# First group of a fused decoder layer: one tile passes all sixteen expert-key sets before the other, and eight sets are loaded a second time

## The chip, the cores and the metric

The kernel runs on one core of a Trainium2 chip. The metric is the device time of one execution in microseconds (us). TensorE (PE) multiplies matrices, VectorE (DVE), ScalarE (ACT) and GpSimd (POOL) compute, SyncE (SP) issues plain DMAs, and POOL also issues the gathers (indirect DMAs).

## The reference, cut to what matters

One decoder layer for 1024 prompt tokens and 64 sample tokens, D_MODEL 1024, all float32:

```
q, c, kr, u_pool, gates = mixer_projections(rmsnorm(x), ...)      # one projection, latent attention, pooling
h = x + (sigmoid(g1) * attn_branch + sigmoid(g2) * pool_branch) @ w_out
y = h + peer(rmsnorm(h))

def peer(xn):                                  # per token
    q = (xn @ peer_w_q) as (8 heads, 2 halves, 128)
    s = q . peer_keys                          # 8 x 2 lists of 128 scores
    top 16 of each half -> 256 sums -> best 16 of 16384 experts, softmax gate
    a = gelu(xn . peer_u[expert])              # 128 rows of u per token, 4 KB each
    return sum(gate * a * peer_v[expert])      # 128 rows of v per token, 4 KB each
```

## The kernel before, in words

The prompt is eight tiles of 128 tokens in three groups of 2, 3 and 3 tiles (`GROUPS_OF`). A group goes through projection, heads, attention, merge, output projection, second norm, and last through the 16 **peer sets** (`w_peer[j]`, 576 KB each: a query projection of 8 x 128 columns and one list of keys). The scores of a set go to DRAM in the layout of **units**: a unit is 128 (token, head) rows, 32 tokens by 4 heads, and 8 units make a tile. DVE finds a unit's best 16 experts in four steps (`top_eight`, `top_sixteen`, `pairs`, `experts`), ACT does its softmax.

The rest is one long stream, written slot by slot (`Experts`). A slot is a **gather place** k, 0 to 1087: POOL gathers 128 rows of `peer_u` (512 KB) into a ring of 10 buffers, DVE takes the dot product (L1990), and `LAG` = 20 places later POOL gathers 128 rows of `peer_v` into a ring of 12, which PE multiplies by diagonal weights (L1945, four gathers at a time). Every 16 dots, ACT does a tanh (L1970), DVE the weights (L2012) and ACT the diagonals (L2026).

Each engine has one program. Group 0 is written ahead of the stream on every engine but POOL. The work of groups 1 and 2, of the paged attention and of the sample tokens is woven into the stream by a plan: `Plan.piece` gives each piece a slot from its estimated us and a `rate` of us per slot, and `main.to(slot)` writes the stream's own instructions up to that slot first. `paced` raises the rate from 2.4 in steps of 0.05 until group 1 ends by slot 228 (its limits are `half_at` <= 210 and `done_at` <= 252). Before: group 1 has base 4 and rate 2.40, its first piece `sum_x` at slot 5, its first chunk at 9.2 and its end at 228. Group 2 has base 230 and rate 2.70.

In group 0 (`g.first`) the sets have room of their own (`p_item`): sets 0 to 6 lie in the ring of the u gathers (`u_at`), sets 7 to 15 in that of the v gathers (`spare`). POOL's place 0 therefore waits for `sets_used` (the semaphore `k_done`, one step each) to reach 2H = 16, and place 10, where the first 12 v gathers stand, for 3H = 24. The order in which PE takes sets and tiles is `g.steps`: (set, first tile, end tile), 24 steps. Tile 0 takes sets 0 to 7, tile 1 sets 0 to 7, then both tiles together sets 8 to 15 (256 columns). The units 0 to 3 (sets 0 to 7 of tile 0) are routed by DVE at once, from SBUF; all others are read back from DRAM.

A step on PE is L1220 (8 matmuls), ACT's copy L1442, PE's key product L1198, ACT's score copy L1464. SP stores the scores of two steps by four DMAs (`store_scores`, L767). Group 1 then begins on ACT with two squares (L1245), which wait until all of group 0's steps are done; PE sums them (L843), ACT takes the root (L1250), DVE the reciprocal (L1499) and the scaled rows (L1507), and PE starts chunk 0 (L887; eleven chunks of 8 matmuls, each recorded as two).

Of the kernel before, what the change touches and what calls it, by code (L numbers as in the profile page):

```python
# [9 lines left out]
ACT = mybir.ActivationFunctionType  # L10
# [4 lines left out]
P = 128  # L15
# [70 lines left out]
def build(nc, I, O):  # L86
    with ExitStack() as ctx:
# [16 lines left out]
        for i, tiles in enumerate(GROUPS_OF):  # L104
            groups.append(paced(i, tile, tiles, base))
            base, tile = groups[-1].done_at + (2 if i else 4), tile + tiles
        assert ex.end + GROUP_WORDS <= HALO, (ex.end, HALO)
# [142 lines left out]
def steps_before(i):  # L250

    return 16 * i + (H if i else 0)


def stores_before(i):

    return 16 * i


def peers_before(r, i):  # L260

    return 16 * (6, 5, 5)[r] * i


class Group:


    def __init__(self, i, tile0, tiles, base, rate):
# [5 lines left out]
        if self.first:  # L274
            self.steps = [(j, 0, 1) for j in range(H)] + [(j, 1, tiles) for j in range(H)] + [(j, 0, tiles) for j in range(H, 2 * H)]
        else:
            self.steps = [(j, 0, tiles) for j in range(2 * H)]
# [51 lines left out]
class Prompt:  # L329
# [428 lines left out]
    def store_scores(self, sp, g, x):  # L758
# [5 lines left out]
        for q in range(4):  # L764
            dst = by_unit[g.tile0 + lo:g.tile0 + hi, 4 * m + q, 32 * i:32 * i + 32, :].rearrange("t p c -> p t c")
            src = self.score_rows(g, x % 2)[32 * q:32 * q + 32, 0:hi - lo]
            sp.dma_start(dst, src.rearrange("p t s k -> p t (s k)")).then_inc(self.stored[x % 2], 16)  # L767

    def keep_first(self, main, g, following):

        sp, env = main.to(0), self.env
        for t in range(g.tiles):
# [5 lines left out]
            if t == 0:  # L778
                sp.wait_ge(self.rows_stored, 32)
                for j in range(4):  # L780
                    for i in range(4):
                        sp.dma_start(self.ex.xrep[j][32 * i:32 * i + 32, :], env["xn2_dram"][32 * j:32 * j + 32, :]).then_inc(self.ex.x0_in, 16)
        self.begin(main, following)
        for x in range(4, 12):
            self.store_scores(sp, g, x)
# [401 lines left out]
    def pe_scores(self, main, g):  # L1187
        t, ps = self.nc.tensor, self.ps
        xn2T = self.xn2T(g)

        def keys(pe, e):
            j, lo, hi = g.steps[e]
# [4 lines left out]
            for q in range(lo, hi):  # L1197
                last = t.matmul(ps[:, self.key_bank(g, e), q * P:(q + 1) * P], self.qb(g, e % 2)[:, q * P:(q + 1) * P], self.p_item(g, j)[:, 8, :],  # L1198
                                start=True, stop=True)
            last.then_inc(self.k_done, 1)  # L1200

        for e, (j, lo, hi) in enumerate(g.steps):
            n = g.sets0 + e
            pe = main.to(g.at(f"s{e}"))
            if g.first and e == 6:
                self.turn_rows(pe, g, 1)
            if g.first and e in (0, 8):
                pe.wait_ge(self.tp_out, 1 if e == 0 else 2)
# [6 lines left out]
            elif e == 0:  # L1215
                for r in range(3):
                    pe.wait_ge(self.p_in[r], 16 * (6, 5, 5)[r])
            for k in range(KD):
                pe = main.to(g.at(f"s{e}", k / (KD + 1)))
                last = t.matmul(ps[:, 2 + e % 2, lo * P:hi * P], self.p_item(g, j)[:, k, :], xn2T[:, k, lo * P:hi * P], start=k == 0, stop=k == KD - 1)  # L1220
            last.then_inc(self.q_done, 1)
# [210 lines left out]
    def act_scores(self, main, g):  # L1432
        s, ps = self.nc.scalar, self.ps
        for e, (j, lo, hi) in enumerate(g.steps):
# [8 lines left out]
            if g.first and e:  # L1443
                self.copy_scores(act, g, e - 1)
            if g.first and e in (13, 16, 18, 20):
                self.rt.softmax(act, (13, 16, 18, 20).index(e))
        if g.first:
            self.copy_scores(act, g, len(g.steps) - 1)

    def copy_scores(self, act, g, e):  # L1450
# [8 lines left out]
        else:  # L1459
            if e in (H, 2 * H):  # L1460
                act.wait_ge(self.rows_stored, 32 if e == H else 64)
            if e % 2 == 0 and x >= 6:
                act.wait_ge(self.stored[x % 2], 64 * (x // 2 - 2))
            last = s.activation(self.score_rows(g, x % 2)[:, 0:hi - lo, e % 2, :], src.rearrange("p (t k) -> p t k", t=hi - lo), ACT.Copy)  # L1464
        last.then_inc(self.k_out, 1)
# [343 lines left out]
class Experts:  # L1809
# [69 lines left out]
    def pool(self, pool):  # L1879
        for k in range(SLOTS):  # L1880
            if k < NU:
                col = self.column(*self.place(k))
                if k == 0:
                    pool.wait_ge(self.sets_used, 2 * H)
                if col % TOPK == 0:
# [894 lines left out]
```

## Time and profile before

| what | us |
|---|---|
| median of 3 runs | 3688.28 (3687.95 to 3689.2) |
| the profiled execution | 3697.77 |
| its span in the trace | 3695.9 |
| mean granted PE clock | 0.891 |

Busy shares of the span: PE 81%, DVE 70%, POOL 66%, ACT 33%. The span is the time from the first to the last recorded instruction. A share of DMA is that of the core's 16 DMA engines that were busy. An engine's idle time counts only where something later waits for it.

### The profile page before, as it was taken

How to read it: one execution, taken by the hardware profiler on the slowest of the kernel's cores; microseconds unless marked ns; L12 is line 12 of the kernel's file. 1: busy time of each engine (PE TensorE's matmuls, PEld its weight loads, DVE VectorE, ACT ScalarE, POOL GpSimd, SP SyncE). 2: the span in 40 equal slices, each digit the busy share in tenths (PEclk: the TensorE clock that was granted, in tenths of full speed). 3: DMA queues.
4: the chain of work that ended last, by engine and by line, in shares of the span. 5: the costliest groups of instructions: out<-in, count | busy, mean ns of one | idle time of the engine just before them, and what ended most of it. 6: DMA issues, size and time to landing. Idle time of an engine off the chain costs nothing.

```text
span 3695.9 us, 45397 instructions
## 1 busy us (share of the span) xinstructions
PE 2976.7 (81%) x13427; PEld 1554.4 (42%) x13427; DVE 2570.4 (70%) x6328; ACT 1202.4 (33%) x3037; POOL 2448.7 (66%) x2196
## 2 busy tenths in 40 slices
PE   8998868986889789988578888888889988556345
PEld 5775334443443454444234444444445554223001
DVE  3327887664488876565688888888888887654653
ACT  2222223211134332220255445544455455210100
POOL 0005667765676667676677877777777776776776
PEclk9999978998999889999799999999999999776568
DMA  7558999999999999999999999999999999999999
GB/s 233 138 190 303 381 349 371 413 413 414 400 390 412 367 345 411 413 413 414 366 386 398 379 383 404 380 376 400 386 401 404 405 404 398 373 411 409 409 400 363
DMA packets 435383, 1386.33 MB, mean 375 GB/s; under 512 B 60794, under 2 KB 118107, under 8 KB 430595
## 3 DMA queue, kind: packets, MB, share of 16 engines
q0 software_dynamic: 313344, 1140.99, 78.8%
q1 hardware_dynamic: 121794, 242.44, 18.3%
q8 instruction: 110, 1.80, 0.2%
q14 instruction: 135, 1.10, 0.1%
HBM read 1353.65 MB, written 29.59 MB: 374 GB/s over the span
## 4 chain that ended last, share of the span: by engine, by line
PE 37%; DMA 20%; DVE 16%; POOL 11%; issue 7%; ACT 4%; DVEq 4%; SPq 1%; ACTq 0%; POOLq 0%
DMA arena<-in_peer_v,arena 12%; POOL arena L1870 11%; PE ps L1945 7%; PE ps L2198 5%; DVE arena L1990 5%; PE ps L887 4%; PE ps L1220 4%; PE ps L1127 3%; DMA arena<-in_w_peer 2%; DMA arena<-in_peer_u,arena 2%; PE ps L2229 2%; DVE arena L2357 2%; PE ps L828 1%; PE ps L1135 1%; DMA arena<-s_dram 1%
## 5 line engine op out<-in xcount | busy, mean ns | idle before, releaser
L1870 POOL DMA_INDIRECT arena<-in_peer_u,arena x1088 | 1226.1, 1127 | 644.9 <-issue 326.4
L1990 DVE CUSTOM_DVE_ANT_0 arena<-arena 128x1024 f32<-128x1024 f32 x1088 | 1317.8, 1222 | 435.7 <-DMA arena<-in_peer_u,arena 409.9
L1870 POOL DMA_INDIRECT arena<-in_peer_v,arena x1088 | 1221.1, 1122 | 571.6 <-issue 296.6
L1945 PE MATMUL ps<-arena 128*32 128x512 f32 x4352 | 666.3, 699 | 309.6 <-DMA arena<-in_peer_v,arena 304.6
L2198 PE MATMUL ps<-arena 128*128 128x512 f32 x1056 | 535.5, 631 | 16.3 <-ACT arena L2294 14.3
L1945 PEld LDWEIGHTS ps<-arena 128*32 128x32 f32 x4352 | 140.5, 120 | 676.7 <-issue 652.6
L2026 ACT ACTIVATE arena<-const,arena 128x32 f32<-128x32 f32 x1088 | 237.7, 308 | 154.1 <-DVE arena L2012 153.8
L1220 PE MATMUL ps<-arena 128*128 128x384 f32 (+2 forms) x896 | 247.9, 429 | 44.8 <-DMA arena<-in_w_peer 44.7
L2294 ACT ACTIVATE arena<-ps 128x512 f32<-128x512 f32 x264 | 157.8, 598 | 384.7 <-PE ps L2198 380.5
L2198 PEld LDWEIGHTS ps<-arena 128*128 128x128 f32 x1056 | 189.5, 200 | 184.9 <-issue 171.5
L2357 DVE TENSOR_REDUCE arena<-arena 128x8 f32<-128x512 f32 x264 | 180.6, 684 | 84.3 <-ACT arena L2294 72.4
L2206 PEld LDWEIGHTS ps<-arena 128*128 128x128 f32 x1056 | 163.2, 195 | 134.4 <-issue 130.5
L1220 PEld LDWEIGHTS ps<-arena 128*128 128x128 f32 x896 | 153.2, 197 | 130.9 <-issue 76.4
L2229 PE MATMUL ps<-arena 128*64 128x257 f32 x528 | 148.3, 431 | 72.7 <-ACT arena L2314 72.7
L887 PE MATMUL ps<-arena 128*128 128x384 f32 (+1 forms) x528 | 171.3, 483 | 19.6 <-DVE arena L1507 10.4
L1127 PE MATMUL ps<-arena 128*128 128x384 f32 x512 | 173.3, 492 | 1.4 <-ACT arena L1386 1.4
L2281 ACT ACTIVATE arena<-ps 128x256 f32<-128x256 f32 (+1 forms) x264 | 107.2, 406 | 205.4 <-PE ps L2184 146.7
L2206 PE MATMUL ps<-arena 128*128 128x64 f32 x1056 | 149.2, 264 | 0.0
L887 PEld LDWEIGHTS ps<-arena 128*128 128x128 f32 x528 | 102.8, 197 | 89.3 <-issue 33.2
L1959 ACT ACTIVATE arena<-arena 32x1024 f32<-32x1024 f32 x120 | 126.4, 1053 | 33.1 <-DVE arena L1990 31.3
L1970 ACT ACTIVATE arena<-arena 128x16 f32<-128x16 f32 x68 | 14.4, 212 | 355.4 <-DVEq L2002 355.4
L1127 PEld LDWEIGHTS ps<-arena 128*128 128x128 f32 x512 | 96.4, 191 | 79.4 <-issue 14.9
(242 smaller groups left out, 3815.4 us busy)
## 6 DMA issues: line engine op xcount, KB each, us to landing
arena<-in_w_peer SPq DMA_DIRECT2D x64, 576.0 KB, 7.4
arena<-in_cache SPq DMA_DIRECT2D x256, 144.0 KB, 6.5
arena<-in_w_merge SPq DMA_DIRECT2D x16, 1536.0 KB, 9.4
arena<-in_peer_u,arena POOLq DMA_INDIRECT x1088, 11.5
arena<-in_peer_v,arena POOLq DMA_INDIRECT x1088, 11.3
arena<-in_w_front SPq DMA_DIRECT2D x33, 512.0 KB, 6.9
arena<-in_w_merge SPq DMA_DIRECT2D x16, 1024.0 KB, 9.2
arena<-in_w_out SPq DMA_DIRECT2D x24, 512.0 KB, 8.2
```

Of the source, the lines that this page charges most:

```text
L887: last = t.matmul(bank, w[:, k, :], x[:, k, :], start=k == 0, stop=k == KD - 1)
L1127: last = t.matmul(ps[:, 2 + 2 * (d % 2) + a, 0:T], ring[:, a * KD + k, :], xnT[:, k, 0:T], start=k == 0, stop=k == KD - 1)
L1220: last = t.matmul(ps[:, 2 + e % 2, lo * P:hi * P], self.p_item(g, j)[:, k, :], xn2T[:, k, lo * P:hi * P], start=k == 0, stop=k == KD - 1)
L1870: self.nc.gpsimd.indirect_dma_start(out=ring[:, slot, :], out_offset=None, in_=self.I[table], in_offset=bass.IndirectOffsetOnAxis(ap=self. ...
L1945: mm = self.nc.tensor.matmul(self.acc[32 * j:32 * j + 32, n, :], self.diag[:, (q0 + j) // 16 % DIAGS, (q0 + j) % 16, :], self.v_ring[:, (q ...
L1990: self.nc.vector.tensor_tensor_reduce(out=u, in0=u, in1=self.xrep[jg % self.XBUF], scale=1.0, scalar=0.0, op0=ALU.mult, op1=ALU.add, accum ...
L2026: last = self.nc.scalar.activation(self.diag[:, c % DIAGS, e, :], self.C["stack"], ACT.Copy, scale=self.wt[:, c % 2, col:col + 1])
L2198: last = t.matmul(self.key, self.cTp[:, j % 2, k * P:(k + 1) * P], self.wuk[:, k, :], start=k == 0, stop=k == 1)
L2206: last = t.matmul(out, self.cTp[:, j % 2, k * P:(k + 1) * P], self.qlat[:, k, b * NS:b * NS + NS], start=j + k == 0, stop=False)
L2229: last = self.nc.tensor.matmul(self.acc_ps[0:NS, 0:KL + 1], self.scs[gi % 2][:, j, :], self.source(j, par)[:, 0:KL + 1], start=j == 0, sto ...
L2294: self.nc.scalar.activation(self.sqp[:, j % 2, :], self.key, ACT.Square).then_inc(self.ksq_done, 1)
L2357: self.nc.vector.tensor_reduce(out=self.ssn[:, j, :], in_=self.sqp[:, j % 2, :].rearrange("p (h d) -> p h d", h=H), axis=AX, op=ALU.add).t ...
```

## The change

Tile 0 now takes all 16 sets (steps 0 to 15), then tile 1 takes sets 8 to 15 (16 to 23) from where they lie, and then sets 0 to 7 (24 to 31) from the three buffers of `p_ring`, into which SP loads them a second time (`load_again`). The u ring is thus free after 8 steps and the v ring after 24 of now 32. All steps of group 0 are of one tile. Counts of sets, stores and loads (`steps_before`, `stores_before`, `peers_before`) follow, as do the steps of ACT after which the softmax of units 1 to 3 stands (17, 21, 25 for 16, 18, 20). Group 1 is planned from base 8: `paced` gives it rate 2.45, `sum_x` at slot 9, the first chunk at 13.2, and the same end at slot 228. Group 2's plan (base 230, rate 2.70) and all later ones are the same as before.

```diff
@@ build
-            base, tile = groups[-1].done_at + (2 if i else 4), tile + tiles
+            base, tile = groups[-1].done_at + (2 if i else 8), tile + tiles
@@ Group
-            self.steps = [(j, 0, 1) for j in range(H)] + [(j, 1, tiles) for j in range(H)] + [(j, 0, tiles) for j in range(H, 2 * H)]
+            self.steps = [(j, 0, 1) for j in range(2 * H)] + [(j, 1, 2) for j in range(H, 2 * H)] + [(j, 1, 2) for j in range(H)]
@@ Prompt
+    def load_again(self, sp, j):
+
+        sp.dma_start(self.p_ring(j % 3), self.I["w_peer"][j]).then_inc(self.p_in[j % 3], 16)
+
@@ keep_first
+        sp.wait_ge(self.q_done, 1)
+        for j in range(3):
+            self.load_again(sp, j)
         self.begin(main, following)
-        for x in range(4, 12):
+        for x in range(4, 16):
+            for again, step in {12: [(3, 25)], 13: [(4, 26), (5, 27)], 14: [(6, 28), (7, 29)]}.get(x, []):
+                sp.wait_ge(self.k_done, step)
+                self.load_again(sp, again)
             self.store_scores(sp, g, x)
@@ pe_scores
+            elif e >= 3 * H:
+                pe.wait_ge(self.p_in[j % 3], 16 * ((6, 5, 5)[j % 3] + j // 3 + 1))
@@ act_scores
-            if g.first and e in (13, 16, 18, 20):
-                self.rt.softmax(act, (13, 16, 18, 20).index(e))
+            if g.first and e in (13, 17, 21, 25):
+                self.rt.softmax(act, (13, 17, 21, 25).index(e))
@@ pool
                 if k == 0:
-                    pool.wait_ge(self.sets_used, 2 * H)
+                    pool.wait_ge(self.sets_used, H)
```

On SP, at the end of group 0, there stood before (L767 are stores of scores, `in_w_front` is the weight of group 1's chunks):

```order
L564 DMA arena<-in_xT 128x8x384
L582 DMA arena<-in_w_front 128x1024 x3
L568 DMA arena<-in_cos 128x384
L568 DMA arena<-in_sin 128x384
L767 DMA s_dram<-arena 32x256 x16
L767 DMA s_dram<-arena 32x2x256 x16
L582 DMA arena<-in_w_front 128x1024
L1737 DMA arena<-s_dram 128x256
```

There stands now:

```order
L771 DMA arena<-in_w_peer 128x1152 x3
L564 DMA arena<-in_xT 128x8x384
L582 DMA arena<-in_w_front 128x1024 x3
L568 DMA arena<-in_cos 128x384
L568 DMA arena<-in_sin 128x384
L767 DMA s_dram<-arena 32x256 x32
L771 DMA arena<-in_w_peer 128x1152
L767 DMA s_dram<-arena 32x256 x4
L771 DMA arena<-in_w_peer 128x1152 x2
L767 DMA s_dram<-arena 32x256 x4
L771 DMA arena<-in_w_peer 128x1152 x2
L767 DMA s_dram<-arena 32x256 x8
```

Three of the eight repeated loads (L771) stand ahead of group 1's first loads and five between stores, and 48 stores stand for 32.

On PE, from group 0's last set to the second batch of v rows (L1945 before, L1961 now), there stood before:

```order
L1220 MATMUL ps<-arena 128x256 x8
L1198 MATMUL ps<-arena 128x128 x4
L843 MATMUL ps<-arena,const 128x384 x8
L887 MATMUL ps<-arena 128x384 x32
L843 MATMUL ps<-arena,const 128x384 x3
L887 MATMUL ps<-arena 128x384 x18
L1945 MATMUL ps<-arena 32x512 x8
L887 MATMUL ps<-arena 128x384 x6
```

and now:

```order
L1236 MATMUL ps<-arena 128x128 x8
L1212 MATMUL ps<-arena 128x128 x2
L853 MATMUL ps<-arena,const 128x384 x8
L897 MATMUL ps<-arena 128x384 x32
L853 MATMUL ps<-arena,const 128x384 x3
L897 MATMUL ps<-arena 128x384 x5
L1961 MATMUL ps<-arena 32x512 x8
L897 MATMUL ps<-arena 128x384 x14
```

The last set is of 128 columns, and 37 chunk matmuls instead of 50 stand ahead of the first batch of v rows. On DVE, 13 dot products instead of 9 stand ahead of group 1's reciprocal (L1499), by the same plan.

## Rows read from the trace of the kernel before

**Rows 1.** The page: DMA share in 40 slices, and the gathers' queue.

```profile
DMA  7558999999999999999999999999999999999999
q0 software_dynamic: 313344, 1140.99, 78.8%
```

**Rows 2.** Stretches: length, busy PE PEld DVE ACT POOL, granted clock, DMA share, GB/s.

```profile
250.00:276.00 26.00, 26.00 (x236) 26.00 (x235) 8.35 (x35) 14.95 (x51) 0.00 (x0) 1.00 0.45 163
276.00:295.00 19.00, 19.00 (x102) 17.06 (x101) 16.65 (x70) 4.15 (x14) 8.14 (x9) 1.00 0.64 213
295.00:310.00 15.00, 13.95 (x74) 12.20 (x72) 13.64 (x44) 4.23 (x12) 2.47 (x3) 1.00 0.46 152
310.00:340.00 30.00, 23.46 (x66) 13.32 (x67) 15.11 (x25) 7.14 (x9) 23.91 (x21) 0.94 0.90 317
340.00:440.00 100.00, 88.16 (x303) 40.38 (x301) 86.69 (x215) 28.90 (x73) 68.73 (x62) 0.91 1.01 400
```

**Rows 3.** The same for later stretches of group 1.

```profile
440.00:460.00 20.00, 15.36 (x59) 6.14 (x60) 17.43 (x43) 6.76 (x26) 9.03 (x9) 0.83 0.89 328
500.00:520.00 20.00, 16.35 (x86) 8.52 (x86) 12.69 (x33) 9.06 (x32) 10.36 (x10) 0.80 0.74 256
620.00:1000.00 380.00, 316.34 (x1228) 158.21 (x1227) 204.64 (x463) 67.88 (x182) 252.62 (x230) 0.92 1.02 411
```

**Rows 4.** POOL's waits, 340 to 1000 us: total us, times, longest.

```profile
POOL arena L1870 <- PE ps L1945: 98.0, 29, 18.5
```

**Rows 5.** POOL's gathers in order of time: start, us, xcount, [idle before <-releaser].

```profile
281.22 1.07 POOL L1870 DMA_INDIRECT arena<-in_peer_u,arena  x1 [280.76 <-PE ps L1198]
309.25 1.59 POOL L1870 DMA_INDIRECT arena<-in_peer_v,arena  x1 [12.22 <-PE ps L1198]
328.74 0.94 POOL L1870 DMA_INDIRECT arena<-in_peer_u,arena  x1 [0.30 <-issue]
```

**Rows 6.** PE in order of time, group 0's steps to the first v batch.

```profile
275.09 1.95 PE L1220 MATMUL ps<-arena 128*128 128x128 f32 x16
277.10 3.62 PE L1220 MATMUL ps<-arena 128*128 128x256 f32 x16
300.27 3.62 PE L1220 MATMUL ps<-arena 128*128 128x256 f32 x16
304.18 3.62 PE L1220 MATMUL ps<-arena 128*128 128x256 f32 x16
322.20 22.57 PE L887 MATMUL ps<-arena 128*128 128x384 f32 x64 [4.05 <-DVE arena L1507]
349.34 4.21 PE L843 MATMUL ps<-arena,const 128*128 128x384 f32 x6 [4.57 <-ACT arena L1259]
365.52 1.92 PE L1945 MATMUL ps<-arena 128*32 128x512 f32 x16
```

**Rows 7.** ACT and DVE in order of time, same stretch.

```profile
290.75 0.31 ACT L1743 ACTIVATE arena<-arena 128x16 f32<-128x16 f32 x1 [1.59 <-DVEq L1782]
300.19 0.31 ACT L1743 ACTIVATE arena<-arena 128x16 f32<-128x16 f32 x1 [3.23 <-DVEq L1782]
309.30 1.48 ACT L1245 ACTIVATE arena<-arena 128x1536 f32<-128x1536 f32 x1
304.22 1.22 DVE L1990 CUSTOM_DVE_ANT_0 arena<-arena 128x1024 f32<-128x1024 f32 x1 [0.23 <-issue]
318.80 2.55 DVE L1499 RECIPROCAL arena<-arena 128x384 f32<-128x384 f32 x1 [4.18 <-ACT arena L1250]
336.62 1.23 DVE L1990 CUSTOM_DVE_ANT_0 arena<-arena 128x1024 f32<-128x1024 f32 x1 [9.71 <-DMA arena<-in_peer_u,arena]
346.88 1.22 DVE L1990 CUSTOM_DVE_ANT_0 arena<-arena 128x1024 f32<-128x1024 f32 x1 [0.82 <-DMA arena<-in_peer_u,arena]
```

**Rows 8.** Loads of peer sets (`in_w_peer`, 64 of 576 KB), whole kernel, issue to landing.

```profile
DMA to landing us min/median/max: 3.3/7.4/23.5
```

**Rows 9.** SP's stores of scores: duration ns min/median/max, first and last start.

```profile
L767 SPq DMA_DIRECT2D s_dram<-arena x96: 302/429/919, 267.6 to 1769.0; - x96
```

More of the change, by code:

```diff
@@ L250, in steps_before, with stores_before @@
 def steps_before(i):
+    return 16 * i + (16 if i else 0)
+def stores_before(i):
     return 16 * i + (H if i else 0)
-def stores_before(i):
-    return 16 * i
 def peers_before(r, i):
-    return 16 * (6, 5, 5)[r] * i
+    return 16 * ((6, 5, 5)[r] * i + ((3, 3, 2)[r] if i else 0))
 class Group:
@@ L1189, in pe_scores, with item @@
         xn2T = self.xn2T(g)
+        def item(e):
+            j = g.steps[e][0]
+            return self.p_ring(j % 3) if g.first and e >= 3 * H else self.p_item(g, j)
         def keys(pe, e):
@@ L1197, in keys @@
             for q in range(lo, hi):
-                last = t.matmul(ps[:, self.key_bank(g, e), q * P:(q + 1) * P], self.qb(g, e % 2)[:, q * P:(q + 1) * P], self.p_item(g, j)[:, 8, :],
+                last = t.matmul(ps[:, self.key_bank(g, e), q * P:(q + 1) * P], self.qb(g, e % 2)[:, q * P:(q + 1) * P], item(e)[:, 8, :],
                                 start=True, stop=True)
@@ L1206, in pe_scores @@
                 self.turn_rows(pe, g, 1)
-            if g.first and e in (0, 8):
+            if g.first and e in (0, 2 * H):
                 pe.wait_ge(self.tp_out, 1 if e == 0 else 2)
@@ L1217, in pe_scores @@
                     pe.wait_ge(self.p_in[r], 16 * (6, 5, 5)[r])
+            elif e >= 3 * H:
+                pe.wait_ge(self.p_in[j % 3], 16 * ((6, 5, 5)[j % 3] + j // 3 + 1))
             for k in range(KD):
                 pe = main.to(g.at(f"s{e}", k / (KD + 1)))
-                last = t.matmul(ps[:, 2 + e % 2, lo * P:hi * P], self.p_item(g, j)[:, k, :], xn2T[:, k, lo * P:hi * P], start=k == 0, stop=k == KD - 1)
+                last = t.matmul(ps[:, 2 + e % 2, lo * P:hi * P], item(e)[:, k, :], xn2T[:, k, lo * P:hi * P], start=k == 0, stop=k == KD - 1)
             last.then_inc(self.q_done, 1)
@@ L1459, in copy_scores @@
         else:
-            if e in (H, 2 * H):
-                act.wait_ge(self.rows_stored, 32 if e == H else 64)
+            if e == H:
+                act.wait_ge(self.rows_stored, 32)
             if e % 2 == 0 and x >= 6:
                 act.wait_ge(self.stored[x % 2], 64 * (x // 2 - 2))
-            last = s.activation(self.score_rows(g, x % 2)[:, 0:hi - lo, e % 2, :], src.rearrange("p (t k) -> p t k", t=hi - lo), ACT.Copy)
+            last = s.activation(self.score_rows(g, x % 2)[:, 0, e % 2, :], src, ACT.Copy)
         last.then_inc(self.k_out, 1)
```

## The prediction

> **What bounds the kernel now.** I read the page first: from the fourth slice of forty on, the DMA engines are nine tenths busy or more, and the gathers alone take 78.8% of them [rows 1]. From 620 to 1000 us the share is 1.02 at 411 GB/s [rows 3]: there the kernel takes as long as its bytes take. At that rate a gather of 512 KB costs 1.28 us of DMA and a peer set of 576 KB (589,824 bytes) 1.44 us. So a change of group 0 can save only DMA time that is idle ahead of such a stretch, and has to pay for each byte it adds.
>
> The windows show where DMA is idle. 250 to 276 us: 55% of 26 us, 14.3 us. 276 to 295: 6.8 us. 295 to 310: 8.1 us. 310 to 340: 3.0 us. Together 32.2 us, and from 340 to 440 nothing (share 1.01) [rows 2]. Later in group 1 there are two more holes, 2.2 us and 5.2 us [rows 3].
>
> The timelines show why. POOL's first gather waits for PE until 281.22, the first v gather until 309.25, and the u gathers go on at 328.74, since the twelve v gathers take 19.5 us to issue [rows 5]. DVE takes its first dot product at 304.22, after the routing of units 0 to 3 [rows 7]. Its reciprocal for group 1 starts at 318.80, at the end of a chain that begins with ACT's squares at 309.30 [rows 7] and ends with PE's chunk 0 at 322.20 [rows 6]. PE reaches the first batch of v rows at 365.52 [rows 6]. From there on PE is what POOL waits for most: 98.0 us in 29 waits between 340 and 1000 us [rows 4].
>
> **The change, part by part.**
>
> *PE in group 0.* A step of one tile comes every 277.10 - 275.09 = 2.01 us, one of two tiles every 304.18 - 300.27 = 3.91 us [rows 6]. Sixteen narrow steps for eight wide ones: 8 x (4.02 - 3.91) = +0.9 us if nothing waits.
>
> *First gathers.* The wait for 8 sets ends ahead of unit 0's routing. The trace shows that routing's end only by the softmax and its pace (unit 2's at 290.75, unit 3's at 300.19, so 9.4 us a unit [rows 7]), so unit 0 is ready at about 276 and POOL starts 5 us sooner. Worth nothing to DVE: its first dot product stays at 304.22, behind the same four routings. It moves four gathers into idle DMA, no more.
>
> *V gathers.* Step 24 starts at 277.10 + 8 x 2.01 = 293.2, the key product of step 23 is done at about 295.3, and the v gathers start at 295.5 for 309.25: 13.7 us sooner. With the same 19.5 us for the twelve, place 10 is issued at 315.0 for 328.74. POOL's own lead is thus 13.7 us.
>
> *The repeated loads.* Three are issued at about 249 and land in the first hole. The other five are a chain through SP. Load 3 waits for step 24 (297.3) and is issued at 297.5. With the median landing of 7.4 us [rows 8] it is there at 304.9, and step 27 runs then; without the wait it would have run at 299.2. Load 4 stands behind the stores of steps 24 and 25, whose score copy stands on ACT behind unit 3's softmax (300.19): stores from 301.3, four of 0.43 us [rows 9], load 4 at 303.0, there at 310.4. Step 28 ends at 312.4 with its key product of step 27; copy and stores take until 314.8; load 6 lands at 322.2. Load 5 (307.2 to 314.6) and load 7 (317.0 to 324.4) lie beside it. Step 31 runs from 324.4 to 326.4. ACT's squares follow a step's end by 309.30 - 307.80 = 1.5 us before, less one 0.3 us key pair now: 327.6. That is 18.3 us later than 309.30. Three landings stand in a row here, so each us of landing counts three times. The stores behind them have no reader until unit 4 is routed at slot 16, later than this.
>
> *Group 1's start.* Squares to chunk 0 took 12.9 us (309.30 to 322.20), so chunk 0 starts at 340.5. On DVE 13 dot products now stand ahead of the reciprocal, not 9; the last of them have their data by 327 (place 12 issued at 317.5, plus the 7.9 us from 328.74 [rows 5] to place 10's dot product at 336.62 [rows 7], plus 1.2), so the reciprocal is at 337.1 and place 13 is held until 342. POOL's ring of ten then stops it at place 22, about 331 to 342. Here most of the 13.7 us lead goes: the dot product of place 15 ended at 348.1 before [rows 7], and ends at about 347.5 now.
>
> *PE to the first v batch.* 64 recorded chunk matmuls took 22.57 us, 0.353 each [rows 6]. Now 37 matmuls, 74 records, 26.1 us, and a sum of 6 records, 2.1 us at the same pace, stand ahead of the batch: 340.5 + 28.2 = 368.7, for 365.52: +3.2 us. Before, 100 records stood there, and PE stood idle 4.57 us for ACT at 349.34 [rows 6], whose copies were behind the tanh of place 15. Now the tanh is ahead of all copies, and I cost that wait at zero. From here PE does the chunks in 2% fewer slots (rate 2.45 for 2.40), which keeps it late by 2 to 5 us until about slot 50.
>
> *The account of DMA.* Added: 8 x 1.44 = 11.5 us. Idle left: of 14.3 us the first three loads take 4.3, leaving 10.0; the 6.8 us from 276 to 295 stay, since the same gathers are held by the routing. From 295 to 367 the work is 37 gathers (47.4 us), five loads (7.2), three chunk weights of 512 KB (3.8) and some 8.5 us of stores and small loads (what is busy there before, 33.9 us, less 18 gathers and two chunk weights): 66.9 of 72 us, 5.1 idle. Sum 21.9 for 32.2: 10.3 saved, 11.5 paid, +1.2 us. If that last stretch were full it would be -3.9; if nothing were saved, +11.5.
>
> *Sum.* The account of bytes says +1.2 (-3.9 to +11.5), PE's chain says +3.2 (2 to 5). The later of two limits holds, and both do in turn until slot 228; I take +3. The base of 8 only splits where group 1 begins; from slot 230 both programs are the same. The profiled execution took 3697.77 us, so 3700.8; against the median of 3688.28 (9.5 us less), 3691.3.
>
> **A rule weighed against the trace.** The repeated loads landed in 3.3 us at the least, 7.4 at the median and 23.5 at the most [rows 8]. The Trainium skill, DMA: Bandwidth & Descriptors, section Anatomy of one DMA, gives 2.0 us plus bytes at 436 GB/s, 3.35 us for a set: by that rule the trace agrees for its quickest load, not for its median. What an unhindered landing would do here is a rival below. The same page, section Queues, rings and completion order, says that each DMA engine takes turns between its queues packet by packet. By it a load on SP's queue takes its share from POOL's gathers at once, which speaks against adding loads just when the v gathers start; the account above charges them in full.
>
> **The rivals.**
>
> *The reloads land quickly* (3.3 us, the least in [rows 8]). Loads 3, 4, 6 and 7 then end step 31 near 317.5, chunk 0 starts at 332 and the first v batch is at 360, 5 us early. PE no longer limits; the bytes do: -3.9 us, 3684. For it: load 3 meets a nearly empty queue. Against: the v gathers are issued every 1.6 us beside it and leave no hole.
>
> *The reloads land late* (slower). From 8.9 us per landing (1.5 above the median, three in a row, 4.5 us) the case passes the bound of 0.2%. At 9.5 us step 31 ends at 333 and the first v batch is at 375, +9.5 us; DMA stands idle meanwhile, so the bytes cannot make it good: 3698. For it: 27 gathers are issued in the same 36 us, and the trace has landings up to 23.5 us.
>
> *The added bytes are paid in full* (slower). All idle time saved before 340 comes back at the ring's stop and at later waits on PE: +11.5, 3700. For it: 98.0 us of such waits [rows 4]. Against: from 340 to 440 the DMA engines have no hole.
>
> *POOL's lead is kept* (faster). If the first stretch fills (-3.9) and the holes at 440 to 460 and 500 to 520 (7.4 us [rows 3]) close too, since the rings are ahead: -11, 3677. For it: 13.7 us of lead. Against: a ring of ten and the reciprocal at place 13 end it, whatever POOL gained.
>
> **How the numbers follow.** My forecast, small and within what can be told apart (0.2%, 7.4 us, is about what a measurement of this kernel tells from no change), has 0.55, with its own range of 3686 to 3697. Quick landings 0.10, late landings 0.17, bytes in full 0.08, lead kept 0.10. Faster by over 0.2% (under 3680.9) is the lead kept: 0.10. Slower (over 3695.7): most of the two slow cases and the upper end of mine, 0.25. Within: 0.65. The range 3681 to 3702 leaves out most of the lead kept and the far end of the slow cases.
>
> **What would show it.** In the new profile: first u gather at 276, first v gather at 295.5, place 10 at 315; five loads between 297 and 318 with landings near 7.4 us; PE waiting for `in_w_peer` some 20 us in steps 27 to 31; ACT's squares at 327.6, reciprocal at 337, place 13 at 342, place 15 ended at 347.5, first v batch at 368.7; DMA idle about 22 us from 250 to 367; total bytes 4.7 MB more. The prediction is wrong if the squares come before 320 or after 332, if DVE passes place 13 before the squares are summed, or if PE's waits after slot 50 differ by more than a few us from before.

## The result and the profile after

| kernel | median us (runs) | ratio to the kernel before, 95% interval |
|---|---|---|
| before, beside it | 3688.28 (8) | 1 |
| changed | 3702.8 (8) | 1.0042, 1.0031 to 1.0053 |
| changed, measured again | 3701.86 (7) | 1.0025, 1.0014 to 1.0036 |

The change makes the kernel slower, by 0.25 to 0.42%: 14.5 us the first time, 9.9 us the second (against 3691.92). The forecast of 3691.3 is missed, and 3702.8 lies just past its upper end of 3702.

The page of the changed kernel: DMA share in 40 slices, all bytes, and the gathers' queue. 1391.07 MB are 4.7 MB more than before; the gathers' share fell from 78.8% to 78.6% [rows 1].

```profile
DMA  7558999999999999999999999999999999999999
DMA packets 436791, 1391.07 MB, mean 376 GB/s; under 512 B 61177, under 2 KB 118490, under 8 KB 432002
q0 software_dynamic: 313344, 1140.99, 78.6%
```

The stretches of [rows 2, 3], in the changed kernel (same columns; the last two numbers are the DMA share and GB/s, the one ahead of them the granted clock):

```profile
250.00:276.00 26.00, 26.00 (x236) 26.00 (x235) 8.69 (x36) 14.68 (x51) 0.00 (x0) 1.00 0.62 226
276.00:295.00 19.00, 19.00 (x173) 19.00 (x172) 16.57 (x71) 5.48 (x23) 8.22 (x9) 1.00 0.78 256
295.00:310.00 15.00, 8.21 (x55) 7.75 (x53) 13.71 (x42) 2.11 (x10) 11.94 (x11) 0.77 0.93 342
310.00:340.00 30.00, 19.22 (x90) 14.97 (x90) 9.02 (x16) 6.42 (x12) 18.61 (x17) 0.83 1.03 415
...
340.00:350.00 10.00, 5.95 (x11) 3.05 (x10) 8.79 (x12) 1.86 (x2) 1.31 (x1) 0.66 0.14 43
370.00:380.00 10.00, 10.00 (x42) 5.08 (x41) 7.37 (x23) 3.83 (x8) 3.68 (x4) 1.00 0.64 227
...
295.00:367.00 72.00, 50.38 (x207) 35.84 (x206) 47.33 (x117) 16.60 (x47) 42.20 (x36) 0.83 0.84 321
367.00:440.00 73.00, 70.61 (x267) 32.71 (x265) 63.47 (x157) 23.50 (x53) 50.68 (x48) 0.99 0.96 375
...
620.00:1000.00 380.00, 323.57 (x1257) 159.02 (x1258) 208.02 (x468) 68.99 (x186) 249.70 (x229) 0.92 1.03 413
```

The holes before 310 filled in part (0.62, 0.78 and 0.93 for 0.45, 0.64 and 0.46). But new ones stand behind them, where the trace of before has 1.03 and 0.94: 340 to 350 has a share of 0.14, and 370 to 380 has 0.64. From 620 on the share is 1.03 for 1.02.

SP in order of time (start, us, xcount): the five repeated loads (L771) between stores.

```profile
297.10 0.42 SPq L771 DMA_DIRECT2D arena<-in_w_peer  x1
300.50 1.79 SPq L767 DMA_DIRECT2D s_dram<-arena  x4
302.33 6.05 SPq L771 DMA_DIRECT2D arena<-in_w_peer  x2
312.88 1.72 SPq L767 DMA_DIRECT2D s_dram<-arena  x4
314.64 5.20 SPq L771 DMA_DIRECT2D arena<-in_w_peer  x2
```

PE in order of time, steps 27 to 31, then the first sum, chunk 0 and the first v batch (answers to [rows 6]):

```profile
303.82 3.75 PE L1236 MATMUL ps<-arena 128*128 128x128 f32 x16 [4.78 <-DMA arena<-in_w_peer]
310.29 2.02 PE L1236 MATMUL ps<-arena 128*128 128x128 f32 x16 [2.30 <-DMA arena<-in_w_peer]
315.72 3.51 PE L1236 MATMUL ps<-arena 128*128 128x128 f32 x16 [3.19 <-DMA arena<-in_w_peer]
322.77 3.40 PE L1236 MATMUL ps<-arena 128*128 128x128 f32 x16 [3.31 <-DMA arena<-in_w_peer]
326.84 2.02 PE L1236 MATMUL ps<-arena 128*128 128x128 f32 x16 [0.44 <-DMA arena<-in_w_peer]
...
331.55 4.51 PE L853 MATMUL ps<-arena,const 128*128 128x384 f32 x8 [1.83 <-ACT arena L1261]
...
344.53 23.37 PE L897 MATMUL ps<-arena 128*128 128x384 f32 x64 [4.05 <-DVE arena L1523]
...
372.99 1.92 PE L1961 MATMUL ps<-arena 128*32 128x512 f32 x16
```

PE waits five times for a repeated load, 14.0 us in all. A load is used 6.7 to 8.1 us after its issue (297.10 to 303.82; 302.33 to 310.29; 314.64 to 322.77), near the 7.4 us of [rows 8], in a stretch whose DMA share is 0.93 to 1.03. Behind a wait, a step takes 3.4 to 3.75 us in three of five cases, for 1.95 before [rows 6].

ACT's squares, DVE (dot products L2006, reciprocal L1515), and under them POOL's gathers, of the same stretch:

```profile
329.93 1.48 ACT L1261 ACTIVATE arena<-arena 128x1536 f32<-128x1536 f32 x1
326.07 1.23 DVE L2006 CUSTOM_DVE_ANT_0 arena<-arena 128x1024 f32<-128x1024 f32 x1 [10.75 <-DMA arena<-in_peer_u,arena]
341.13 2.55 DVE L1515 RECIPROCAL arena<-arena 128x384 f32<-128x384 f32 x1 [10.93 <-ACT arena L1266]
345.89 1.22 DVE L2006 CUSTOM_DVE_ANT_0 arena<-arena 128x1024 f32<-128x1024 f32 x1
```

```profile
276.39 1.07 POOL L1886 DMA_INDIRECT arena<-in_peer_u,arena  x1 [275.93 <-DVEq L1822]
296.89 0.94 POOL L1886 DMA_INDIRECT arena<-in_peer_v,arena  x1 [0.31 <-issue]
316.53 0.94 POOL L1886 DMA_INDIRECT arena<-in_peer_u,arena  x1 [0.30 <-issue]
332.55 0.94 POOL L1886 DMA_INDIRECT arena<-in_peer_u,arena  x1 [0.30 <-issue]
347.68 1.31 POOL L1886 DMA_INDIRECT arena<-in_peer_u,arena  x1 [14.19 <-DVE arena L2006]
375.41 0.94 POOL L1886 DMA_INDIRECT arena<-in_peer_v,arena  x1 [6.59 <-PE ps L1961]
```

Read the three views together. The set loads are late, so ACT's squares are late (329.93 for 309.30 [rows 7]) and DVE stands 10.93 us for the root ahead of its reciprocal. The dot product of place 13 stands behind that reciprocal, at 345.89. POOL's ring is full, and it issues nothing for 14.19 us. The DMA queue is worked off meanwhile and runs dry: that is the 0.14 of 340 to 350. POOL then waits 6.59 us for PE's first v batch, and that is the 0.64 of 370 to 380.

### The profile page after: what moved, and what is told of

Read it like the earlier page. It is cut to its first block, busy times and chain, and to the rows that moved or that the text cites. A ratio compares the mean times of both kernels' runs of the same rounds, so it can differ in the third digit from the quotient of the medians.

```text
span 3699.4 us, 45721 instructions
## 1 busy us (share of the span) xinstructions
PE 3005.1 (81%) x13555; PEld 1568.7 (42%) x13555; DVE 2568.5 (69%) x6328; ACT 1204.0 (33%) x3053; POOL 2436.4 (66%) x2196
## 2 busy tenths in 40 slices
DMA packets 436791, 1391.07 MB, mean 376 GB/s; under 512 B 61177, under 2 KB 118490, under 8 KB 432002
## 3 DMA queue, kind: packets, MB, share of 16 engines
q0 software_dynamic: 313344, 1140.99, 78.6%
## 4 chain that ended last, share of the span: by engine, by line
PE 37%; DVE 19%; DMA 18%; POOL 10%; issue 7%; ACT 4%; DVEq 4%; SPq 1%; ACTq 0%; POOLq 0%
DMA arena<-in_peer_v,arena 11%; POOL arena L1886 10%; PE ps L1961 7%; DVE arena L2006 7%; PE ps L2214 6%; PE ps L897 5%; PE ps L1236 4%; DMA arena<-in_w_peer 3%; PE ps L1137 2%; DVE arena L2373 2%; PE ps L2245 2%; PE ps L838 1%; ACT arena L2042 1%; PE ps L1045 1%; PE ps L1145 1%
## 5 line engine op out<-in xcount | busy, mean ns | idle before, releaser
L2006 DVE CUSTOM_DVE_ANT_0 arena<-arena 128x1024 f32<-128x1024 f32 x1088 | 1317.1, 1222 | 419.5 <-DMA arena<-in_peer_u,arena 392.9
L1961 PE MATMUL ps<-arena 128*32 128x512 f32 x4352 | 676.7, 708 | 296.2 <-DMA arena<-in_peer_v,arena 290.0
L2214 PE MATMUL ps<-arena 128*128 128x512 f32 x1056 | 536.0, 631 | 16.2 <-ACT arena L2310 14.1
L1961 PEld LDWEIGHTS ps<-arena 128*32 128x32 f32 x4352 | 141.8, 122 | 673.0 <-issue 650.8
L1236 PE MATMUL ps<-arena 128*128 128x128 f32 (+1 forms) x1024 | 251.5, 400 | 58.2 <-DMA arena<-in_w_peer 58.2
L2214 PEld LDWEIGHTS ps<-arena 128*128 128x128 f32 x1056 | 188.3, 199 | 184.3 <-issue 171.0
L2222 PEld LDWEIGHTS ps<-arena 128*128 128x128 f32 x1056 | 165.5, 198 | 136.4 <-issue 133.5
L1236 PEld LDWEIGHTS ps<-arena 128*128 128x128 f32 x1024 | 162.0, 201 | 140.9 <-issue 87.7
L897 PEld LDWEIGHTS ps<-arena 128*128 128x128 f32 x528 | 103.2, 198 | 91.1 <-issue 35.7
L1137 PEld LDWEIGHTS ps<-arena 128*128 128x128 f32 x512 | 96.4, 191 | 83.4 <-issue 16.8
L2245 PEld LDWEIGHTS ps<-arena 128*64 128x64 f32 x528 | 75.4, 153 | 131.6 <-ACT arena L2330 86.6
```

The costliest lines, as they stand in the source:

```text
L897: last = t.matmul(bank, w[:, k, :], x[:, k, :], start=k == 0, stop=k == KD - 1)
L1137: last = t.matmul(ps[:, 2 + 2 * (d % 2) + a, 0:T], ring[:, a * KD + k, :], xnT[:, k, 0:T], start=k == 0, stop=k == KD - 1)
L1236: last = t.matmul(ps[:, 2 + e % 2, lo * P:hi * P], item(e)[:, k, :], xn2T[:, k, lo * P:hi * P], start=k == 0, stop=k == KD - 1)
L1961: mm = self.nc.tensor.matmul(self.acc[32 * j:32 * j + 32, n, :], self.diag[:, (q0 + j) // 16 % DIAGS, (q0 + j) % 16, :], self.v_ring[:, (q ...
L2006: self.nc.vector.tensor_tensor_reduce(out=u, in0=u, in1=self.xrep[jg % self.XBUF], scale=1.0, scalar=0.0, op0=ALU.mult, op1=ALU.add, accum ...
L2214: last = t.matmul(self.key, self.cTp[:, j % 2, k * P:(k + 1) * P], self.wuk[:, k, :], start=k == 0, stop=k == 1)
```

## The experiments

Theory A: the last five repeated loads are a chain that delays group 1's start; the reciprocal holds the dot products and with them POOL's ring, PE's first v batch is late, and both open new DMA holes. Rival B: the 4.7 MB are simply paid for. Rival C: the plan (base 8, rate 2.45) costs PE more per slot.

**Only the plan, in the kernel before.**

```diff
-            base, tile = groups[-1].done_at + (2 if i else 4), tile + tiles
+            base, tile = groups[-1].done_at + (2 if i else 8), tile + tiles
```

> The kernel before with only the base of group 1 moved from 4 to 8 (rate 2.45, same end at slot 228); order of the sets, loads and gathers as before. Theory A (the last reloads make group 1 start late on PE, ACT and DVE, and that lateness is kept): within 3 us of before, 3685 to 3691. Theory B (the eight loads' bytes, 11.5 us of DMA, are paid in full): the same, 3685 to 3691. Theory C (the later and denser plan of group 1 costs): slower by about 10 to 15 us, 3698 to 3703.

Measured: 3695.34 (11 runs), ratio 1.0007 (0.9998 to 1.0016). This lies between the ranges of A and B and that of C: 4.3 us over the median of before beside it (3691.07). The plan alone costs at most 0.16% and does not make the loss. But one of the two stops is in this trace too, with squares at 309.70 and no set loaded again. The reciprocal stands behind 13 dot products whose rows come late, so chunk 0 starts only at 340.82, and POOL waits 7.01 us for PE's first v batch:

```profile
340.82 23.81 PE L887 MATMUL ps<-arena 128*128 128x384 f32 x64 [20.87 <-DVE arena L1507]
372.13 0.94 POOL L1870 DMA_INDIRECT arena<-in_peer_v,arena  x1 [7.01 <-PE ps L1945]
```

The DMA share from 370 to 380 is 0.63 here and 0.64 in the changed kernel, so late set loads are not needed for that hole. From 340 to 350 it is 1.03: that hole is not made by the plan.

**Only the order and the loads**, the changed kernel with the 8 of that line set back to 4.

> The changed kernel with the base of group 1 back at 4 (rate 2.40): the plan of before with the new order of sets and the reloads. Theory A: the reciprocal stands at place 9 again and holds the dot products from place 9 on until about 342 us, so as slow as the changed kernel or slower, 3702 to 3712. Theory B: as the changed kernel, 3700 to 3704. Theory C: back to within 4 us of before, 3686 to 3692.

Measured: 3708.03 (5), 1.0048 (1.0034 to 1.0062), slower than the changed kernel. With the new order base 8 helps: four fewer dot products wait behind the late reciprocal, and POOL's longest stop there is 19.88 us with base 4 and 14.19 with base 8. C falls as the cause of the loss.

**The chain taken away** (the five loads behind the first three are left out):

```diff
-            for again, step in {12: [(3, 25)], 13: [(4, 26), (5, 27)], 14: [(6, 28), (7, 29)]}.get(x, []):
-                sp.wait_ge(self.k_done, step)
-                self.load_again(sp, again)
```

> The changed kernel with the first three of the eight repeated loads only; steps 27 to 31 use what lies in the three buffers, so the scores of tile 1 for sets 3 to 7 come from other sets (left out: five loads and their waits). Theory A: the squares of group 1 come at about 311 us instead of 331, and most of the loss is gone, 3684 to 3690. Theory B: only the 7.2 us of the five loads go, 3694 to 3697. Theory C: no gain, 3699 to 3704.

Measured: 3685.16 (11), 0.9987 (0.9978 to 0.9996). The whole loss is gone: 5.9 us under before beside it, so 16 to 20 us under the changed kernel, of which the bytes of the five loads are 7.2. Squares are at 311.54, the first v batch at 358.71.

**The bytes without the chain**: eight loads of 512 KB in the kernel before, near the places of the repeated ones, that no compute engine waits for (SP waits for an earlier one before it issues the next but one).

```diff
+    def extra(self, sp, n):
...
+        sp.dma_start(dst, self.I["w_peer"][n][:, 0:8, :]).then_inc(done, 16)
```

> The kernel before with eight added loads of 512 KB (4.2 MB, 10.2 us of DMA at 411 GB/s) into words that nothing reads: three where the change loads three sets, the others between the stores of scores up to the end of group 0; nothing on PE, ACT or DVE waits for them. Theory A: at most 3 us slower, 3688 to 3692. Theory B: about 10 us slower, 3697 to 3700. Theory C: no change, 3686 to 3691.

Measured: 3690.52 (11), 0.9999 (0.999 to 1.0008). 4.2 MB cost at most 0.08% where they fall into the holes of group 0 of the kernel before. So bytes are not paid for as such, and B falls for this kernel; in the changed one the v gathers take a part of these holes, and there the version with early loads below decides.

**Both kernels once more**, unchanged, for the size of the loss and of chance.

> The changed kernel itself once more, for a second trace and a time against the kernel before on one chip. If the loss is a property of the change: 12 to 16 us slower than before again, and ahead of slot 230 the trace stands 3 to 8 us behind one of before. If the first time was an accident of one chip: within 5 us of before.

> The kernel before itself once more, as a control. Its ratio shows what the comparison gives for no change (0.999 to 1.001), and its trace whether the first trace of before, 9.5 us over the median of its runs, was an unusually slow one: if so this one is 5 to 10 us shorter, and is ahead of it by some us at gather place 232 already.

Measured: changed 3701.86 (7), 1.0025 (1.0014 to 1.0036); before 3690.35 (11), 0.9998 (0.9989 to 1.0006). The loss is there again, but at 9.9 us it is smaller than the 12 to 16 expected. The second trace of before is 10.8 us shorter than the first (3685.1 for 3695.9), and the two of the changed kernel stand within 0.1 us of each other at place 232 (1032.12 and 1032.05).

**All eight loads, nearly without the chain**: repeated sets 3 to 6 go early into words that are free then, and only set 7 waits for a buffer. The core of the edit (`pieces_again` names the places):

```diff
+        for j in range(3, 7):
+            self.load_again(sp, j)
-            for again, step in {12: [(3, 25)], 13: [(4, 26), (5, 27)], 14: [(6, 28), (7, 29)]}.get(x, []):
-                sp.wait_ge(self.k_done, step)
-                self.load_again(sp, again)
+            if x == 12:
+                sp.wait_ge(self.k_done, 25)
+                sp.wait_ge(self.p_in[1], 16 * (5 + 2))
+                self.load_again(sp, 7)
```

> The changed kernel with seven buffers for the repeated loads instead of three: sets 3 to 6 go, right after group 1's first loads, into words of the group's area that are free then, and only set 7 waits for a step. Same bytes, same order, same plan. Theory A (lateness of group 1's start): no step waits for a load, the squares come at about 311 us, and the time is that of the version with three loads, 3684 to 3689, faster than both kernels. Theory B (bytes): as the changed kernel, 3700 to 3704. Theory C (plan): the same as B.

Measured: 3688.2 (12), 0.9994 (0.9985 to 1.0003). The same bytes, the same order and the same plan as the changed kernel, 14 us less. The seven pieces of sets 3 to 6 are issued from 260.94 on, and the DMA share from 250 to 276 is 0.89. PE waits for none of these loads. The squares come at 315.02, later than the 311 expected, and from 340 to 350 the share is 0.95:

```profile
315.02 1.49 ACT L1281 ACTIVATE arena<-arena 128x1536 f32<-128x1536 f32 x1
```

This is A's clearest support: what differs is when the loads come (and that four of them come in seven pieces). With it B falls for the changed kernel too.

**A longer chain**: two buffers for three (`p_ring((0, 1, 2, 0, 1, 0, 1, 0)[j])`, and waits for steps 25, 26, 28, 29, 30).

> The changed kernel with two buffers for the repeated loads 3 to 7 instead of three, so that four or five landings stand in a row instead of three and the squares come at about 342 us, some 12 us later. Theory A: 8 to 14 us slower than the changed kernel, 3711 to 3717. Theories B and C: as the changed kernel, 3700 to 3704.

Measured: 3717.09 (5), 1.0061 (1.0048 to 1.0074), 15 us slower than the changed kernel beside it (3701.86), a little more than expected. Squares are at 346.84, and POOL's stop at the reciprocal grows from 14.19 to 30.90 us:

```profile
364.58 1.31 POOL L1886 DMA_INDIRECT arena<-in_peer_u,arena  x1 [30.90 <-DVE arena L2006]
```

**The plan moved further**, base 12 and base 16 for 8 in the changed kernel, and base 4 in the version whose loads come early.

> The changed kernel with group 1 planned from place 12 instead of 8 (rate 2.50 instead of 2.45, the same end at slot 228): the reciprocal of group 1 stands four dot products later on DVE, and the first chunk at slot 17.2. Theory A (the last repeated loads delay the squares to about 330 us; the dot products, POOL's ring and so DMA are held by the reciprocal behind them, and then by PE's late first chunks): the hold takes less, place 24 starts 3 to 6 us earlier than the 351 of the changed kernel, the first batch of v rows starts earlier since fewer chunks stand ahead of it; 3694 to 3699, a few us below the changed kernel. Rival (PE's work per slot is what binds after place 52, and a denser plan makes it worse): place 24 earlier but place 232 not, 3701 to 3706.

> The changed kernel with group 1 planned from place 16 (rate 2.55, first chunk at slot 21.1, the same end). Base 4, 8 and 12 gave 3708, 3702 and 3694. Theory A (each four places free four dot products and their ring buffers from the hold of the late reciprocal, and leave fewer chunks ahead of the first v rows): one step more in the same direction, smaller since most of the hold is gone, 3690 to 3695. Rival (the denser plan of 2.55 us a slot now binds PE): 3696 to 3702.

> The version of the change in which only one set waits for a buffer (3688.2 us, as fast as before), with group 1 planned from place 4 at rate 2.40 as in the kernel before. Theory A says that base 8 is worth something only because the squares come late: here, with the squares near 315 us and POOL 13 us ahead, base 4 holds POOL's ring earlier and should cost 1 to 5 us: 3688 to 3693. Rival (the denser plan of base 8 costs PE, as the 1.0007 of base 8 in the kernel before allows): 2 to 4 us faster, 3684 to 3686.

Measured: base 12 3694.42 (11), 1.001 (1.0001 to 1.0019); base 16 3701.4 (6), 1.0028 (1.0016 to 1.0041); early loads with base 4 3694.35 (11), 1.0006 (0.9997 to 1.0015). With late squares the times for base 4, 8, 12 and 16 are 3708, 3702, 3694 and 3701. POOL's longest stop at DVE is 19.88, 14.19, 15.60 and 9.75 us: the step from 4 to 8 shortens it as A says, the gain from 8 to 12 does not come that way. Place 24 did start earlier with base 12 (335.07, 16 us and not 3 to 6), but only because the stop moved to place 27. The squares moved too, to 333.69 with base 12 and 339.23 with base 16. Base 16 was expected to gain a little more, and that was wrong; why it turned was not followed up. Early loads with base 4 are slower than with base 8, as A says, but by some 6 us and not 1 to 5, and the two intervals overlap.

**PE kept busy in its waits**: idle matmuls ahead of each wait for the last five loads, six in one kernel and three in the other.

```diff
+                if j >= 3:
+                    for n in range(6):
+                        t.matmul(ps[:, 4, :], self.C["ident"], self.buf(3072, 512), start=True, stop=True)
```

> The changed kernel with six idle matmuls (128 x 512, into a PSUM bank that nothing reads then) on PE ahead of each of its waits for the last five repeated loads, so that PE is not idle in them. It leaves the chain of loads as it is. Clock theory (PE's waits lower its granted clock to 0.77 to 0.83, steps 27 to 31 take 3.4 to 3.75 us for 1.95, the first sums 4.5 for 2.8, the first chunks are slower too; about 4 us of the miss is this): granted clock near 1.0 from 295 to 340 us, squares at 327 to 328 and chunk 0 at 340 to 341 instead of 344.5, 3697 to 3700. Chain theory (landings alone set when each step runs; the slow steps lie beside them): squares within 1 us of 330 to 332 or later, since the idle matmuls can also delay a step, and 3701 to 3704.

> Three idle matmuls instead of six ahead of each wait for the last five repeated loads: some 2.7 us of PE's time each instead of the 5.32 measured, so that they fit into the waits and no longer push the steps. Clock theory (some 4 us of the miss is PE's lower granted clock after its waits): clock near 1.0 from 295 to 340 us, steps of 1.95 us, squares near 327 to 328, chunk 0 at 340 to 342 for the 344.5 of the changed kernel, and 2 to 4 us faster than it, 3698 to 3700. Chain theory (the landings set the steps): squares within 1 us of the changed kernel's 330 to 332, 3701 to 3704. In the version with six, squares 7 us later cost only 1 to 2 us in all; so a gain of more than 2 us here would be surprising even where the squares come sooner.

Measured: six 3703.78 (10), 1.0028 (1.0018 to 1.0037); three 3694.3 (11), 1.0012 (1.0003 to 1.0021). PE with six, where L1235 are the idle matmuls:

```profile
307.57 5.32 PE L1235 MATMUL ps<-arena,const 128*128 128x512 f32 x12
312.72 1.95 PE L1239 MATMUL ps<-arena 128*128 128x128 f32 x16
314.73 5.32 PE L1235 MATMUL ps<-arena,const 128*128 128x512 f32 x12
319.88 1.95 PE L1239 MATMUL ps<-arena 128*128 128x128 f32 x16
```

and with three:

```profile
304.88 3.79 PE L1239 MATMUL ps<-arena 128*128 128x128 f32 x16 [3.18 <-DMA arena<-in_w_peer]
308.89 3.64 PE L1235 MATMUL ps<-arena,const 128*128 128x512 f32 x6
312.36 1.95 PE L1239 MATMUL ps<-arena 128*128 128x128 f32 x16
...
323.87 3.38 PE L1239 MATMUL ps<-arena 128*128 128x128 f32 x16 [2.16 <-DMA arena<-in_w_peer]
```

With six, PE rests 0.27 us in all at these waits, the granted clock is 1.00 from 295 to 310 and each step takes 1.95 to 2.05 us, but the idle matmuls (5.32 us) are themselves in the chain: squares at 337.21. With three, PE still waits at two loads, and the steps behind those two run at the lower level; squares at 333.20, later than the 329.93 of the changed kernel. So neither test brought the squares forward, and what the slow steps cost stays unsettled. The version with three is faster than the changed kernel all the same, by 5.7 to 10.3 us (each against before beside it), and not by the way that either theory named. Its interval and that of the changed kernel measured again (1.0014 to 1.0036) overlap.

For the first sum the traces of unchanged kernels say more. Here it is in the second trace of before and in the second of the changed kernel:

```profile
310.97 4.51 PE L843 MATMUL ps<-arena,const 128*128 128x384 f32 x8 [1.94 <-ACT arena L1245]
333.59 2.82 PE L853 MATMUL ps<-arena,const 128*128 128x384 f32 x8 [1.83 <-ACT arena L1261]
```

In the first traces it is the other way round: 2.82 before, 4.51 changed. From squares to chunk 0 it takes 14.6 us with the slow sum and 12.9 with the quick one, in both kernels. So the slow sum costs 1.7 us, but it comes and goes with the execution and is no part of the change.

**One account for all.** In each trace the stretch from 250 to 440 us has a DMA share. Its idle part (1 - share) x 190 us is set against 29.5 us, the mean of two traces of the kernel before (0.84 and 0.85). Cost = idle - 29.5 + the added bytes (11.5 us; 4.3 for three loads; 10.2 for eight of 512 KB). "Measured" is the median less that of before beside it.

| kernel | share | idle us | account us | measured us | first v batch |
|---|---|---|---|---|---|
| two buffers | 0.77 | 43.7 | +25.7 | +25.2 | 389.10 |
| base 4 | 0.82 | 34.2 | +16.2 | +17.0 | 381.76 |
| six idle matmuls | 0.83 | 32.3 | +14.3 | +12.5 | 379.48 |
| changed | 0.85 | 28.5 | +10.5 | +14.5 | 372.99 |
| base 16 | 0.85 | 28.5 | +10.5 | +11.3 | 372.63 |
| three idle matmuls | 0.85 | 28.5 | +10.5 | +4.2 | 375.35 |
| changed, again | 0.86 | 26.6 | +8.6 | +9.9 | 372.54 |
| base 12 | 0.86 | 26.6 | +8.6 | +3.1 | 370.62 |
| before, plan of base 8 | 0.82 | 34.2 | +4.7 | +4.3 | 369.72 |
| before, extra loads | 0.90 | 19.0 | -0.3 | -0.6 | 364.16 |
| early loads, base 4 | 0.91 | 17.1 | -0.9 | +3.1 | 365.51 |
| early loads | 0.92 | 15.2 | -2.8 | -3.7 | 362.52 |
| five loads left out | 0.91 | 17.1 | -8.1 | -5.9 | 358.71 |

The rows of four of them, in this order: changed, two buffers, early loads, before with extra loads.

```profile
250.00:440.00 190.00, 166.00 (x876) 113.55 (x874) 136.06 (x378) 60.27 (x173) 101.11 (x91) 0.93 0.85 322
```

```profile
250.00:440.00 190.00, 154.42 (x840) 111.80 (x838) 121.13 (x342) 53.61 (x161) 87.85 (x80) 0.90 0.77 290
```

```profile
250.00:440.00 190.00, 169.48 (x914) 112.44 (x914) 143.69 (x397) 61.01 (x175) 106.66 (x97) 0.96 0.92 348
```

```profile
250.00:440.00 190.00, 172.21 (x792) 110.29 (x791) 141.44 (x386) 60.42 (x163) 102.07 (x93) 0.96 0.90 344
```

Eleven of thirteen agree within 4.0 us; a share's last digit alone is 1.9 us. Three idle matmuls (6.3 off) and base 12 (5.5 off) are faster than their account. A share is that of one execution, and "measured" is a median of several. The profiled execution of base 12 took 3698.59 us, +7.3, and is 1.3 off; that of three idle matmuls (3694.11) stays 6.5 off. The two traces of before are the account's weak spot: by their shares they are 1.9 us apart, by their spans 10.8. So over a range of 30 us the time goes with the DMA holes between 250 and 440 us and the bytes added, whichever edit made them; for a few us the account is no proof.

## Why the prediction was wrong

*First gathers and v gathers: right.* First u gather 276.39 (276 forecast), first v gather 296.89 (295.5), place 10 at 316.53 (315.0).

*The repeated loads: right in kind, 2.3 us short.* The chain through SP, the landings and the queue order came as written: squares at 329.93 for 327.6 (331.97 in the second trace). PE's waits for these loads are 14.0 us for the 20 forecast. What was not in it are the slow steps, which take 5 us more than five of 1.95. The trace of the changed kernel grants PE 0.77 of its clock from 295 to 310 and 0.83 from 310 to 340, where it had 1.00 and 0.94 [rows 2]. PE stood waiting for a load ahead of each slow step, and 3.75 us is nearly twice 1.95: the 1.2 GHz level and the 2.4 GHz one. The Trainium skill, TensorE: Matmul & The Clock Gate, section HAM oscillation — how this bites in real kernels, tells of an engine that waits for loads between short pieces of work and starts each at the lower clock; with that rule the trace agrees for three of the five steps, while the one behind 2.30 us of waiting took 2.02 us. The forecast costed these waits as lost time alone. The rule of the Trainium skill that gives the forecast's 3.35 us for an unhindered landing is stated there (DMA: Bandwidth & Descriptors, section Anatomy of one DMA) for DMAs that GpSimd issues, and these loads are issued by SP; no term of the sum rests on it.

*Squares to chunk 0: 1.7 us short by chance.* 14.6 us (329.93 to 344.53) for 12.9; the first sum's matmuls took 4.51 us. In the second trace the squares are 2.0 us later, the sum is quick, and chunk 0 comes at 344.88, nearly the same. So chunk 0 is at 344.53 for 340.5, the reciprocal at 341.13 for 337.1, place 13 at 345.89 for 342, place 15 ended at 351.5 for 347.5, the first v batch at 372.99 for 368.7. The order of these events was right, and all are 3.9 to 4.3 us late. The gather that the ring stops is that of place 23, not 22: it waits for the dot product of place 13.

*The account of DMA: this is the step that failed.* It put 5.1 us of idle time between 295 and 367 and none after it, 21.9 in all. Measured are 16% of 72 = 11.5 us to 367, 4% of 73 = 2.9 us to 440, and 14.1 us ahead of 295 (9.9 and 4.2, for 16.8): 28.5. That is 6.6 us more, which makes +1.2 into +7.8. It took the length of the stretch, 72 us, less the work in it as the idle time, as though the queue could not run dry in between. The work was counted too high as well: of 37 gathers 35 were issued by 367, and the 33.9 us that it calls busy there before are those from 295 to 340 [rows 2], not to 367. But POOL's stop at the ring was in the same forecast, from 331 to 342. It came (14.19 us, ended at 347.68), and from 340 to 350 the DMA engines moved 43 GB/s. What had been issued early was done early too, and nothing stood behind it. "From 340 to 440 the DMA engines have no hole" was true of before only: the stop that made a hole had moved there.

*The sum: +3 where the account gives 8 to 11.* It took PE's chain (+3.2) as the later of two limits. PE's chain came at +7.5 (372.99 for 365.52 [rows 6]; the second trace of before has 361.71), and the account at about +10.

*The anchor: sound for the median, not for the trace.* The forecast of 3691.3 is the median of before and 3 us, and needs no trace. The forecast for a profiled execution, 3700.8, adds the 3 us to 3697.77, as though the 9.5 us between that execution and the median were a constant. They are not. A second trace of the kernel before has a span of 3685.1 us. Here is the start of the u gather at place 232, in the first trace of before, in its second, and in the changed kernel:

```profile
1031.89 0.94 POOL L1870 DMA_INDIRECT arena<-in_peer_u,arena  x1 [0.30 <-issue]
```

```profile
1021.40 0.94 POOL L1870 DMA_INDIRECT arena<-in_peer_u,arena  x1 [0.30 <-issue]
```

```profile
1032.12 0.94 POOL L1886 DMA_INDIRECT arena<-in_peer_u,arena  x1 [0.30 <-issue]
```

The first trace of before had lost 10 us inside group 1: it is 4.2 us behind at place 200 (902.37 for 898.22) and 10.5 at place 232. No run shows why. The changed kernel's own profiled execution was near its median (3701.14 and 3702.8). That the forecast for a traced execution, 3700.8, comes so near 3701.14 is two errors that cancel: too small a change on too slow a base.

*The rivals.* Quick landings and the kept lead did not come, nor did late landings (6.7 to 8.1 us, where 8.9 was the bound). Nearest is "the added bytes are paid in full": its mechanism, idle time that comes back at the ring's stop and at later waits on PE, is what the trace shows (from 340 to 1000 us POOL waits 28.9 us for DVE, for 10.9 before, and 102.8 for PE, for 98.0), and its +11.5 is near the 9.9 and 14.5 measured. It was given 0.08 on the ground that no hole stood from 340 to 440. Its name misleads, though: the same bytes are free when they come early.

*What stays open.* How much of the 4 us at group 1's start is the slow steps. How the second hole is to be shared between the late squares and the plan, which makes one of 0.63 by itself. Why base 12 gains and base 16 does not. Why three idle matmuls give 6 to 10 us back: at place 232 that kernel is at 1034.87, behind the changed one, and the gain arises later, where both programs are the same. And 14.5 against 9.9 us for the same pair of kernels, of which the account explains 8.6 to 10.5.

## What to carry to other kernels

Before you move work into idle DMA time, walk through the issuing queue's next stop with the new times: a lead ends at the next full ring, and the hole that it filled opens again behind the stop. Reload into buffers that are free early, so that no compute step waits for a landing behind another step: here that alone was worth 14 us, with the same bytes. Take the base for times from the runs' median with a second trace beside it, never from one profiled execution by a constant difference.

## What was not expected of the hardware

A step of eight 128-column matmuls took 1.95 us while PE ran on and 3.38 to 3.79 us behind a wait of 2.16 to 4.78 us for a load; but the wait's length alone does not decide: behind 2.30 us it took 2.02 in one trace, and behind 2.29 us it took 3.13 in the other trace of the same kernel. A sum of eight matmuls took 4.51 us in one execution and 2.82 in another, in both kernels, behind waits of 1.83 to 1.94 us for ACT. Two executions of one program (before) stood 10.5 us apart at place 232, although their medians over 8 to 27 runs lie between 3688.3 and 3691.9.
